# Rotary halves exchanged by DMAs instead of a rotation product in both projections

### Which function is being tuned?

```python
def rms_norm(x, g):
    return x * rsqrt(mean(x * x, axis=-1) + EPS) * g

def rope(x, pos):                       # HEAD_DIM = 64, half = 32
    x1, x2 = x[..., :half], x[..., half:]
    return concatenate([x1 * cos - x2 * sin, x2 * cos + x1 * sin], axis=-1)

q = rope(rms_norm((hn @ w_in)[q part], q_g), pos)
k = rope(rms_norm((hn @ w_in)[k part], k_g), pos)
```

### What does the change do?

The rotation product, its operand split and its matrix are taken out. SyncE instead issues four DMAs for each third, each of 32 partitions by 344 columns, that copy the evacuated third with the halves of each head exchanged into a tile where the high half of the split was. The sign goes into the sine table. The DMAs of chunk n+1 are issued between the load of unit n+3 and the store of chunk n (layer A); VectorE waits for them where it waited for the product.

```diff
-            for bank, m, hi, lo, n, used, ready in (
-                    (1, rot, qg_hi, qg_lo, 1, rot_used, rot_ready),
-                    (0, blk, sq_hi, sq_lo, 2, ln_done, ssq_ready)):
-                pe.wait_ge(aux_split, 2 * (3 * q + t) + n)
-                pe.wait_ge(used, 3 * q + t)
-                pe.matmul(aux[:, bank, 0:TH], m, third(hi, t), start=True, stop=False)
-                pe.matmul(aux[:, bank, 0:TH], m, third(lo, t), start=False, stop=True) \
-                    .then_inc(ready, 1)
+            n = 3 * q + t
+            pe.wait_ge(sq_lo_ready, n + 1)
+            pe.wait_ge(ln_done, n)
+            pe.matmul(aux[:, 0, 0:TH], blk[:], third(sq_hi, t), start=True, stop=False)
+            pe.matmul(aux[:, 0, 0:TH], blk[:], third(sq_lo, t), start=False, stop=True).then_inc(ssq_ready, 1)
+
+        def rotate_sp(sp, c, t):
+
+            sp.wait_ge(acc_evac, 3 * c + t + 1)
+            for r in range(0, P, HD // 2):
+                o = r + HD // 2 if r % HD == 0 else r - HD // 2
+                sp.dma_start(third(q_rot, t)[r:r + HD // 2], third(qg, t)[o:o + HD // 2]).then_inc(rot_in[t], 16)
...
         def proj_split(v, c, q, t):
 
-            n = 3 * q + t
-            v.wait_ge(acc_evac, 3 * c + t + 1)
-            v.tensor_copy(third(qg_hi, t), third(qg, t)).then_inc(qg_split, 1)
-            v.wait_ge(qg_split, n + 1)
-            v.tensor_tensor(third(qg_lo, t), third(qg, t), third(qg_hi, t).bitcast(F32), ALU.subtract) \
-                .then_inc(aux_split, 1)
-            v.wait_ge(sq_split, n + 1)
+            v.wait_ge(sq_split, 3 * q + t + 1)
             v.tensor_tensor(third(sq_lo, t), third(sq_p, t), third(sq_hi, t).bitcast(F32), ALU.subtract) \
-                .then_inc(aux_split, 1)
+                .then_inc(sq_lo_ready, 1)
...
-            v.wait_ge(rot_ready, 3 * q + t + 1)
-            v.tensor_tensor(s2, aux[:, 1, 0:TH], third(rope[:, 1, :], t), ALU.mult).then_inc(rot_used, 1)
-            v.wait_ge(qk_step, 2 * n + 1)
-            v.wait_ge(rot_used, 3 * q + t + 1)
+            v.wait_ge(rot_in[t], 64 * (q + 1))
+            v.tensor_tensor(s2, third(q_rot, t), third(rope[:, 1, :], t), ALU.mult).then_inc(qk_step, 1)
+            v.wait_ge(qk_step, 3 * n + 2)
             v.tensor_tensor(s1, s1, s2, ALU.add).then_inc(qk_step, 1)
...
         def proj_a_sp(sp):
-            with sp.Fori(0, 24 // BODY) as i:
+            for t in range(NT):
+                rotate_sp(sp, CH, t)
+            with sp.Fori(0, 24 // BODY - 1) as i:
                 for e in range(BODY):
                     load(sp, wcols(w_in, e + 3 + BODY * i), U_QKV + 3 + e, BODY, i)
+                    for t in range(NT):
+                        rotate_sp(sp, CH + e + 1 + BODY * i, t)
                     store_chunk(sp, CH + e + BODY * i, e % 2, scratch[e + BODY * i])
...
         def proj_b_sp(sp):
...
             load(sp, wcols(w_q, 1), U_KV + 3)
+            for t in range(NT):
+                rotate_sp(sp, CH_B, t)
             for n in range(2 + B_CHUNKS):
                 if n + 4 < 2 + B_CHUNKS:
                     load(sp, wcols(w_q, n + 2), U_KV + n + 4)
...
+                if 0 < n < 1 + B_CHUNKS:
+                    for t in range(NT):
+                        rotate_sp(sp, CH_B + n + 1, t)
...
                 store_chunk(sp, CH_B + n, n % 2, scratch[A_CHUNKS + n])
```

More of the change, by code:

```diff
@@ L62 @@
 U_END = U_FFN1 + FFN_UNITS
-C_ID, C_ONES, C_E64, C_E128, C_BLK, C_ROT = 0, 128, 256, 264, 272, 400
-C_MASK = 528
+C_ID, C_ONES, C_E64, C_E128, C_BLK = 0, 128, 256, 264, 272
+C_MASK = 400
 C_COS, C_SIN = C_MASK + 7 * P, C_MASK + 7 * P + T
@@ L79, in shape_constants @@
     c[:, C_BLK:C_BLK + P] = i[:, None] // HD == i[None, :] // HD
-    for m in range(P):
-        half = m % HD < HD // 2
-        c[m + HD // 2 if half else m - HD // 2, C_ROT + m] = -1.0 if half else 1.0
     c[:, C_E64:C_E64 + NS] = i[:, None] % NS == np.arange(NS)
@@ L97, in shape_constants @@
     c[:, C_COS:C_COS + T] = np.cos(ang.astype(np.float64))
-    c[:, C_SIN:C_SIN + T] = np.sin(ang.astype(np.float64))
+    c[:, C_SIN:C_SIN + T] = np.where(i[:, None] % HD < HD // 2, -1.0, 1.0) * np.sin(ang.astype(np.float64))
     return c
@@ L130, in build @@
         cst = sb("cst", [P, C_BLK])
-        head_ops = sb("head_ops", [P, 2, P], F32R)
+        blk = sb("blk", [P, P], F32R)
         rope = sb("rope", [P, 2, T])
@@ L151, in build @@
         ones = cst[:, C_ONES:C_ONES + P]
-        blk, rot = head_ops[:, 0, :], head_ops[:, 1, :]
         def carve(*sizes):
@@ L192, in build @@
         sq_split = sem("sq_split")
-        qg_split = sem("qg_split")
-        aux_split = sem("aux_split")
+        sq_lo_ready = sem("sq_lo_ready")
         ssq_ready = sem("ssq_ready")
-        rot_ready = sem("rot_ready")
+        rot_in = [sem(f"rot_in{t}") for t in range(NT)]
         ln_done = sem("ln_done")
         r_ready = sem("r_ready")
-        rot_used = sem("rot_used")
         qk_step = sem("qk_step")
@@ L485, in build @@
         GAINS_IN = 16 * (5 + 8)
-        mask_stage, op_stage = arena[:, 6144:6144 + 7 * P], arena[:, 7430:7430 + 2 * P]
+        mask_stage, op_stage = arena[:, 6144:6144 + 7 * P], arena[:, 7430:7430 + P]
         head_rows, norm_rows = arena[0:46, 7168:7296], arena[0:5 * KC, 7296:7424]
@@ L510, in conv_tables_pe @@
                 pe.wait_ge(ln_done, 3 * Q_B)
-                pe.wait_ge(rot_used, 3 * Q_B)
             if n >= 2:
@@ L555, in consts_dve @@
             v.tensor_copy(masks[:], mask_stage).then_inc(const_set, 1)
-            v.tensor_copy(head_ops[:].rearrange("p a n -> p (a n)"), op_stage).then_inc(const_set, 1)
+            v.tensor_copy(blk[:], op_stage).then_inc(const_set, 1)
             for h in range(2):
@@ L645, in build @@
         outb = [ob0, ob1]
-        sq_hi, qg_hi, sq_lo, qg_lo = f_hi[:, 0, :], f_hi[:, 1, :], f_lo[:, 0, :], f_lo[:, 1, :]
+        sq_hi, sq_lo, q_rot = f_hi[:, 0, :], f_lo[:, 0, :], f_hi[:, 1, :].bitcast(F32)
         def third(x, t):
@@ L737, in proj_dve @@
             v.tensor_tensor(s1, third(qg, t), third(rope[:, 0, :], t), ALU.mult).then_inc(qk_step, 1)
-            v.wait_ge(rot_ready, 3 * q + t + 1)
-            v.tensor_tensor(s2, aux[:, 1, 0:TH], third(rope[:, 1, :], t), ALU.mult).then_inc(rot_used, 1)
-            v.wait_ge(qk_step, 2 * n + 1)
-            v.wait_ge(rot_used, 3 * q + t + 1)
+            v.wait_ge(rot_in[t], 64 * (q + 1))
+            v.tensor_tensor(s2, third(q_rot, t), third(rope[:, 1, :], t), ALU.mult).then_inc(qk_step, 1)
+            v.wait_ge(qk_step, 3 * n + 2)
             v.tensor_tensor(s1, s1, s2, ALU.add).then_inc(qk_step, 1)
-            v.wait_ge(qk_step, 2 * n + 2)
+            v.wait_ge(qk_step, 3 * n + 3)
             v.wait_ge(r_ready, 3 * q + t + 1)
@@ L808, in proj_a_sp @@
         def proj_a_sp(sp):
-            with sp.Fori(0, 24 // BODY) as i:
+            for t in range(NT):
+                rotate_sp(sp, CH, t)
+            with sp.Fori(0, 24 // BODY - 1) as i:
                 for e in range(BODY):
                     load(sp, wcols(w_in, e + 3 + BODY * i), U_QKV + 3 + e, BODY, i)
+                    for t in range(NT):
+                        rotate_sp(sp, CH + e + 1 + BODY * i, t)
                     store_chunk(sp, CH + e + BODY * i, e % 2, scratch[e + BODY * i])
-            for n in range(24, A_CHUNKS):
+            for n in range(24 - BODY, A_CHUNKS):
                 if n == 26:
@@ L823, in proj_a_sp @@
                     attn_a_loads(sp, 1, "k")
+                if n + 1 < 24:
+                    for t in range(NT):
+                        rotate_sp(sp, CH + n + 1, t)
                 store_chunk(sp, CH + n, n % 2, scratch[n])
```

### What does the profiler show before the change?

One profiled execution on the slowest core, in us unless ns is written; L12 is line 12 of the kernel. 1 busy time (PEld: TensorE's weight loads), 2 busy tenths in 40 slices (PEclk: granted clock), 3 DMA queues, 4 the chain that ended last, 5 costly groups with the idle time before them and its releaser, 6 DMA issues.

```text
span 2885.0 us, 45858 instructions
## 1 busy us (share of the span) xinstructions
PE 2693.3 (93%) x17524; PEld 2628.7 (91%) x17524; DVE 1794.1 (62%) x2807; ACT 976.9 (34%) x1822; POOL 743.8 (26%) x364
## 2 busy tenths in 40 slices
PE   4999999888888999999999979898999999999997
PEld 3999999777778999999999969798999999999997
DVE  6778841455544666666666777894266666666666
ACT  3666632655413122122112245683131111121111
POOL 2211122334212222222222243362222222222220
PEclk7999999877878999999999989898999999999999
DMA  3222232434345433443343402543734444434341
GB/s 106 80 87 73 88 125 88 145 116 108 101 138 131 92 84 84 91 84 84 85 90 84 85 18 74 161 154 107 136 78 91 86 91 84 84 84 88 90 82 62
DMA packets 219857, 275.65 MB, mean 96 GB/s; under 512 B 29562, under 2 KB 191746, under 8 KB 217666
## 3 DMA queue, kind: packets, MB, share of 16 engines
q1 hardware_dynamic: 219746, 274.17, 38.1%
HBM read 237.90 MB, written 125.62 MB: 126 GB/s over the span
## 4 chain that ended last, share of the span: by engine, by line
PE 78%; DVE 8%; issue 5%; ACT 3%; POOL 2%; DMA 2%; SPq 1%; DVEq 0%; ACTq 0%; POOLq 0%
PE acc L367 22%; PE acc L369 22%; PE acc L368 21%; PE aux L2192 2%; PE aux L1761 1%; PE aux L688 1%; PE aux L687 1%; PE acc L2179 1%; PE acc L1686 1%; DVE arena L1218 1%; PE acc L2162 1%; PE acc L1729 1%; DVE arena L1237 1%; DVE f_lo L1239 1%; PE acc L1720 1%
## 5 line engine op out<-in xcount | busy, mean ns | idle before, releaser
L367 PE MATMUL acc<-xh,w_hi 128*128 128x344 f32 x3504 | 1132.7, 323 | 38.4 <-DVE xl L582 14.7
L369 PE MATMUL acc<-xh,w_lo 128*128 128x344 f32 x3504 | 1125.6, 321 | 0.0
L368 PE MATMUL acc<-xl,w_hi 128*128 128x344 f32 x3504 | 1125.3, 321 | 0.0
L342 POOL TENSOR_TENSOR w_lo<-w_raw,w_hi 128x1024 fp32r<-128x1024 f32 x194 | 500.7, 2588 | 1791.3 <-ACT w_hi L332 1791.3
L367 PEld LDWEIGHTS acc<-xh,w_hi 128*128 128x128 f32 x3504 | 664.3, 190 | 49.8 <-issue 24.1
L369 PEld LDWEIGHTS acc<-xh,w_lo 128*128 128x128 f32 x3504 | 664.1, 190 | 0.0
L368 PEld LDWEIGHTS acc<-xl,w_hi 128*128 128x128 f32 x3504 | 663.9, 189 | 0.2
L912 DVE TENSOR_TENSOR hT<-hT,acc 128x1032 f32<-128x1032 f32 x184 | 225.9, 1229 | 384.9 <-PE acc L369 384.9
L332 ACT CAST w_hi<-w_raw 128x1024 fp32r<-128x1024 f32 x194 | 202.2, 1052 | 586.6 <-PE acc L369 515.8
L367 PE MATMUL acc<-f_hi,w_hi 128*128 128x344 f32 x1056 | 341.5, 323 | 21.2 <-DVE f_lo L1239 15.7
L369 PE MATMUL acc<-f_hi,w_lo 128*128 128x344 f32 x1056 | 339.1, 321 | 0.0
(11 more groups left out here) (288 smaller groups left out, 3178.3 us busy)
## 6 DMA issues: line engine op xcount, KB each, us to landing
out_a_w_sample<-in_cache_a_kv_w SPq DMA_DIRECT2D x23, 2848.0 KB
w_raw<-in_ffn_w_up SPq DMA_DIRECT2D x88, 512.0 KB, 3.9
scratch<-arena SPq DMA_DIRECT2D x46, 516.0 KB, 3.1
w_raw<-in_ffn_w_down SPq DMA_DIRECT2D x44, 512.0 KB, 3.5
w_raw<-in_a_w_in SPq DMA_DIRECT2D x36, 512.0 KB, 4.3
out_a_w_sample<-in_cache_a_kv_w SPq DMA_DIRECT2D x8, 2044.0 KB
arena<-in_cache_a_kv_w SPq DMA_DIRECT2D x24, 512.0 KB, 3.8
w_raw<-scratch SPq DMA_DIRECT2D x17, 512.0 KB, 4.0
```

The lines of the kernel that those rows point to most:

```text
L342: pool.tensor_tensor(w_lo[:, slot, :], w_raw[:, slot, :], w_hi[:, slot, :].bitcast(F32), ALU.subtract).then_inc(lo_ready, 1)
L367: pe.matmul(out, whi, ahi, start=first, stop=False)
L368: pe.matmul(out, whi, alo, start=False, stop=False)
L369: return pe.matmul(out, wlo, ahi, start=False, stop=last)
```

### How fast was the old version?

| | before |
|---|---|
| time, median of 3 runs | 2886.64 us (2886.34 to 2886.99) |
| span of the profiled execution | 2885.0 us |
| TensorE busy | 2693.3 us (93%) |
| VectorE busy | 1794.1 us (62%) |
| ScalarE busy | 976.9 us (34%) |
| GpSimd busy | 743.8 us (26%) |
| DMA queue q1 | 274.17 MB, 38.1% of 16 engines |

### What did the forecast say?

Layer A's projection was expected to pass from TensorE's bound to the weight-load loop: 2886.6 + 33 there - 10 in layer B, about 2909 us. Predicted 2908 us, 8 times in 10 between 2860 and 2938.

### Faster or slower?

Slower: a run takes 1.9% more time than it did.

| | before | after |
|---|---|---|
| time, median | 2886.64 us | 2943.2 us (2939.93 to 2944.1) |
| ratio to before | | 1.0194 (95% interval 1.0181 to 1.0207) |
| span of the profiled execution | 2885.0 us | 2942.3 us |
| TensorE busy | 2693.3 us | 2686.3 us |
| VectorE busy | 1794.1 us | 1684.2 us |

The changed kernel is slower by 56.6 us, although TensorE and VectorE have less to do. The chain of work that ended last shows where the time went: its shares by engine before, and then after, by engine and by line.

What follows compares the result with a forecast made beforehand.

Steps and rivals of the forecast that it cites:

- The gain on TensorE: Layer A's projection: two matmuls fewer in each of 99 thirds, 198 x 0.157 = 31 us, if TensorE stays the bound.
- The loop: Layer A, from weight load to next load: grows from 13.2 to 14.6 us a chunk, about 33 us over 23 chunks.
- slack: Layer A's loop: ScalarE's waits on others after the landing, 0.62 us for TensorE, part of VectorE's 1.17, about 1.3.
- the issue of four exchanges: Layer A's queue, after the last third's evacuation: four issues of about 0.4 us, making store and load about 2.4 us later.
- a slower landing: Layer A's weight load: landing perhaps 0.3 us later still, on top of the later issue.
- the sum: Whole kernel: 2886.6 + 33 for layer A - 10 for layer B, about 2909 us.
- Layer B: Loads run a chunk further ahead: 54 matmuls or 8 us gained, plus a little for shorter waits, 10 us.
- The strongest other side: Exchanges issue in 0.1 us or less, layer A's loop stays under 12.3 us: 31 us gained, 2856 us; faster 0.23.

### Why the prediction had the right cause and too small a loss

**The main cause.** The change cost 56.6 us, 2943.2 us against 2886.64. In layer A the queue that issues the exchanges also issues the weight loads, in program order. Each load came to stand behind the last third's evacuation and four exchanges. ScalarE takes the weights' cast (the making of their high half) ahead of the chunk's evacuations and most of its statistics, so in a chunk in mid-stage it stood for 6.1 us instead of 1.2, and TensorE waited 58.4 us in all for its logarithms. A chunk took 15.73 us instead of 13.22. With the loads issued one chunk earlier and every exchange kept, TensorE's wait fell to 4.5 us, the pace to 12.25 us a chunk and the time to 2861.9 us, 0.9% under before; the same move in the kernel before changed nothing (0.9995).

**The gain on TensorE.** The prediction counted 198 matmuls of 157 ns, 31 us to gain as long as TensorE sets the pace. The size holds: with the loads issued one chunk earlier a chunk took 12.25 us where 12.3 had been worked out, 0.97 under the 13.22 of before.

**The loop.** The prediction named it (load, landing, ScalarE's work up to the last evacuation, exchanges, store, next load), and gave it 14.6 us a chunk: 13.2, less 1.3 of slack, plus 2.7 by which the next load would come and land later. It measured 15.73. The slack was right: from landing to last evacuation ScalarE took 9.24 us before and 7.95 after, 1.29 less. The step that failed is the issue of four exchanges, put at 0.4 us each from the records of loads and stores (0.35 to 0.39). An exchange's own record is 0.59 us, and the four, up to the store's issue, took 2.63 us, 0.66 each, so 1.0 us a chunk was missing. Of the 0.3 us for a slower landing about half came, 4.47 us against 4.33 in the mean over the stage, and the step from store to load was as before, 0.70 us in the mean. Over the 21 chunks the pace was 1.1 us above the forecast, 24 us.

**What the sum left out.** The first load of layer A's loop stands behind all twelve exchanges of the first chunk and was issued at 84.81 us instead of 76.81. Chunk 1 was stored 13 us late, where the sum had two chunks at 1.4 us each. That is 10 us more. The loss in layer A's projection was 65.7 us against 33 forecast. The 24 and the 10 are 34 of the 35 us by which the time, 2943.2 us, lay above the forecast of 2908, a little past the 2938 at which its range ended.

**Layer B.** Forecast 10 us of gain, measured 10.8. There the loads run a chunk further ahead, and in that projection VectorE waited for exchanges 3.4 us in all, at its end.

**The strongest other side** was that the queue issues an exchange in 0.1 us or less and the loop stays under TensorE's 12.3 us. The issue took 0.66 us, so its condition failed. Its place for the time, 2856 us, was nearly reached by another way, by moving the load: 2861.9 us. What was missing fits the start, where 7.4 us stayed lost: VectorE waited 7.33 us there for the first exchanges, which landed 5.2 us after their issue, beside a weight load, where 1.9 us is the median in the stage. That is read from the trace, and no run tested it apart.

**Price by DMA, not by byte.** With two DMAs of 64 partitions a third instead of four of 32, the same bytes but whole heads swapped, the pace was 14.37 us a chunk and the time 2901.6 us. With eight of 16 partitions it was 22.3 us a chunk and 3149.5 us, in one run. So the loop holds the issue time of the DMAs.

### What carries over to other kernels?

Before putting DMAs in a queue, look at what stands behind them there: a small copy costs the queue its issue (0.6 to 0.7 us here) and the wait in front of it, and both are passed on to the next load. Where a wait for a load shows in the profile on an engine that also feeds the bottleneck, even a short one such as ScalarE's 1.20 us, the slack of that loop is to be worked out before the work that the bottleneck loses is counted as gain. And issue the loads ahead of anything that waits for results of the running step: that alone turned 2943 us into 2862.

### What did the runs show of the hardware?

- DMAs of one queue differ in what they cost it. Back to back, the exchanges took 0.63 us each, whether of 32 or of 16 partitions, and their records have a median of 0.59 us. Loads of 512 KB and stores of 516 KB show records of 0.40 and 0.44 in the same kernel, and four loads of the prompt at its start took 0.46 us each, back to back. An exchange of 43 KB landed 1.9 us (median) after its issue, so its issue is a third of that:

```profile
f_hi<-arena SPq DMA_DIRECT2D x240, 43.0 KB, 1.9
```

  The Trainium skill, page "DMA: Bandwidth & Descriptors", section "Issuing engines are not separate DMA queues", says that starting DMAs from several engines saves only the sequencer's time to start them, usually small beside the DMA. Here it was not small: 12 issues took about 8 us of a chunk's 15.7. Issuing the exchanges from a second queue was not tried.

- TensorE's granted clock fell to half, 1.2 GHz, for 60 us in the profiled execution of the kernel with the loads ahead, in attention and its output, where the change does nothing. The rows are 20 us stretches of that kernel and then of before:

```profile
823.00:843.00 20.00, 14.39 (x59) 13.08 (x60) 4.97 (x15) 0.71 (x2) 1.80 (x1) 0.50 0.18 60
843.00:863.00 20.00, 20.00 (x84) 20.00 (x83) 1.54 (x3) 0.00 (x0) 0.00 (x0) 0.50 0.22 72
863.00:883.00 20.00, 20.00 (x84) 20.00 (x83) 1.54 (x3) 0.00 (x0) 0.00 (x0) 0.50 0.26 78
```

```profile
860.00:880.00 20.00, 20.00 (x159) 20.00 (x158) 2.57 (x5) 0.00 (x0) 0.00 (x0) 1.00 0.60 167
```

  In 20 us 84 matmuls ran there (48 of a sample's attention, 36 of the output product), against 159 (104 and 55). TensorE had rested 5.6 of the 20 us from 823 to 843, and then, busy throughout, it stayed at half clock for two stretches more. Between two pieces that stand in both chains around this stretch it took 99.9 us, against 75.9 in the kernel before. That is about the 24 us by which this execution lay above the median of its kernel, 2861.9, so its projection shows the pace and this later stage is not typical. Why the clock stayed low was not tested.
